# Splitting four two-head key products into eight one-head products

**Profile.** The page is one execution under the profiler, slowest core; times in us unless marked ns, Lnnn a source line. Parts: engine busy times, 40 slices in busy tenths (PEclk is TensorE's granted clock), DMA queues, the critical chain, the costliest instruction groups (busy, mean ns, idle before and its releaser), DMA issues.

```text
span 845.5 us, 17068 instructions
## 1 busy us (share of the span) xinstructions
PE 818.6 (97%) x6668; PEld 707.5 (84%) x6668; DVE 525.3 (62%) x1048; ACT 412.8 (49%) x945; POOL 74.8 (9%) x102
## 2 busy tenths in 40 slices
PE   7999999999999999999999999999999999999995
PEld 6997788888888888778999998888888888887674
DVE  3266365656665557766933566666567676778777
ACT  4234533443544455432324555765666565687710
POOL 3020010000000000000310010001100100121002
PEclk9999999999999999999999999999999999999998
DMA  7632121211423333414143334333332433344113
GB/s 234 151 100 71 50 64 51 70 33 33 146 63 115 90 124 118 157 56 130 57 132 101 114 107 133 101 97 117 120 102 88 128 127 113 115 125 131 57 33 124
DMA packets 67533, 86.25 MB, mean 102 GB/s; under 512 B 6016, under 2 KB 53920, under 8 KB 67456
## 3 DMA queue, kind: packets, MB, share of 16 engines
q1 hardware_dynamic: 63712, 74.47, 28.6%
q0 software_dynamic: 3744, 10.70, 4.0%
HBM read 74.25 MB, written 10.90 MB: 101 GB/s over the span
## 4 chain that ended last, share of the span: by engine, by line
PE 81%; issue 9%; DVE 4%; ACT 3%; POOL 2%; DMA 1%; SPq 0%; DVEq 0%; POOLq 0%; ACTq 0%
PE turn L952 24%; PE pair L952 17%; PE value L952 16%; PE proj L952 15%; PE turn L992 3%; PE turn L1168 2%; PE value L992 1%; POOL rstd L925 1%; PE proj L992 1%; PE proj L1168 1%; DVE w_lo L1598 1%; ACT w_hi L1368 1%; DMA x_sb<-in_x_prompt_dram 1%; DVE probs L1711 0%; PE pair L992 0%
## 5 line engine op out<-in xcount | busy, mean ns | idle before, releaser
L1598 DVE TENSOR_TENSOR w_lo<-stage,w_hi 128x512 fp32r<-128x512 f32 (+1 forms) x136 | 91.8, 682 | 112.0 <-ACT w_hi L1368 111.6
L952 PE MATMUL turn<-w_hi,xT_hi 128*128 128x256 f32 (+2 forms) x348 | 108.7, 312 | 0.9 <-DVE xT_lo L1603 0.6
L952 PE MATMUL turn<-w_hi,xT_lo 128*128 128x256 f32 (+2 forms) x348 | 104.7, 301 | 0.0
L952 PE MATMUL turn<-w_lo,xT_hi 128*128 128x256 f32 (+2 forms) x348 | 104.7, 301 | 0.0
L1368 ACT CAST w_hi<-stage 128x512 fp32r<-128x512 f32 (+1 forms) x144 | 87.5, 616 | 20.8 <-PE value L952 6.5
L952 PEld LDWEIGHTS turn<-w_hi,xT_hi 128*128 128x128 f32 x348 | 66.4, 191 | 3.9 <-DVE x_sb L1841 1.4
L952 PEld LDWEIGHTS turn<-w_hi,xT_lo 128*128 128x128 f32 x348 | 66.3, 191 | 2.5
L952 PEld LDWEIGHTS turn<-w_lo,xT_hi 128*128 128x128 f32 x348 | 66.4, 191 | 2.3 <-issue 0.2
L1711 DVE TENSOR_TENSOR_SCAN probs<-probs 128x512 f32<-128x512 f32 (+4 forms) x80 | 61.5, 801 | 1.6
L1448 ACT ACTIVATE work<-pair,peak 128x512 f32<-128x512 f32 (+4 forms) x80 | 41.0, 516 | 43.4 <-DVE peak L1700 43.3
L952 PE MATMUL proj<-w_hi,xT_hi 128*128 128x256 f32 (+2 forms) x194 | 58.8, 303 | 0.3
(11 more groups left out here) (526 smaller groups left out, 2068.9 us busy)
## 6 DMA issues: line engine op xcount, KB each, us to landing
stage<-in_w_in_odd_dram SPq DMA_DIRECT2D x64, 256.0 KB, 2.7
stage<-in_w_in_even_dram SPq DMA_DIRECT2D x44, 256.0 KB, 2.8
k_c<-in_cache_sb_k_dram SPq DMA_DIRECT2D x32, 256.0 KB, 3.5
v_c<-in_cache_sb_v_dram SPq DMA_DIRECT2D x32, 256.0 KB, 2.9
mlaK<-in_cache_diff_k_dram SPq DMA_DIRECT2D x8, 512.0 KB, 4.3
mlaK<-in_cache_diff_v_dram SPq DMA_DIRECT2D x8, 512.0 KB, 4.8
stage<-in_w_out_even_dram SPq DMA_DIRECT2D x16, 256.0 KB, 2.7
stage<-in_w_out_odd_dram SPq DMA_DIRECT2D x16, 256.0 KB, 2.6
```

Of the source, the lines that this page charges most:

```text
L952: return nc.tensor.matmul(o, l, r, start=first, stop=last)
L1598: v.tensor_tensor(piece(w_lo[:, sec % 2, words]), piece(stage[:, n % STAGES, :]), piece(w_hi[:, sec % 2, words].bitcast(F32)), ALU.subtrac ...
```

**Timings so far.**

| what | before |
|---|---|
| median of three runs | 847.32 us |
| profiled execution, own time | 847.32 us |
| its span | 845.5 us |
| TensorE matmul busy | 818.6 us, 97% |
| VectorE busy | 525.3 us, 62% |
| ScalarE busy | 412.8 us, 49% |
| mean granted TensorE clock | 0.996 of full speed |
| chain that ended last: TensorE's share | 81% |
| TensorE's longest wait, in all | 5.3 us, for `x_prompt` from memory |
| its next longest, in all | 1.2 us, for VectorE's `work` (L1736) |

**Computes.**

```python
q = (_rmsnorm(q_lat, q_g) @ w_uq).reshape(b, s, MLA_HEADS, MLA_QK_DIM)
q_abs = jnp.einsum('bshn,chn->bshc', q[..., :MLA_NOPE_DIM], w_uk)
ckv = _rmsnorm(ckv, kv_g)
...
s = (jnp.einsum('bqhc,bkc->bhqk', q_abs, ckv) + jnp.einsum('bqhr,bkr->bhqk', q_rope, krope)).astype(jnp.float32)
s = jnp.where(_chunk_mask(qpos, kpos), s * (MLA_QK_DIM ** -0.5), NEG_INF)
p = jax.nn.softmax(s, axis=-1).astype(ckv.dtype)
```

**Modification.** Each of the four `kn` jobs becomes two, one for each head. Each uses 64 columns of `w_uk` and fills 64 partitions of a bank of its own, and VectorE takes one copy from each bank. The scores wait for both jobs of their pair.

```diff
         if t < PT_TILES:
-            jobs += [("kn", t)]
+            jobs += [("kn", 2 * t), ("kn", 2 * t + 1)]
...
                 elif kind == "kn":
-                    pair = job[1]
+                    h = job[1]
                     for t in range(PT_TILES):
                         wait_drained(pe, ("latT", t))
                     wait_bank(pe, job)
-                    mm(ps(job)[:, :], w_uk[:, 2 * pair * NOPE:2 * (pair + 1) * NOPE], latT[:, 2, 0:SEQ], True, True).then_inc(done, 1)
+                    mm(ps(job)[0:NOPE, :], w_uk[:, h * NOPE:(h + 1) * NOPE], latT[:, 2, 0:SEQ], True, True).then_inc(done, 1)
...
-                        wait_drained(pe, ("kn", pair))
                         for i in range(2):
+                            wait_drained(pe, ("kn", 2 * pair + i))
                             wait_drained(pe, ("qT", t, i))
...
                 elif kind == "kn":
                     wait_filled(dve, job)
-                    v.tensor_copy(mlaK[0:NOPE, 2 * job[1], :], ps(job)[0:NOPE, :])
-                    v.tensor_copy(mlaK[0:NOPE, 2 * job[1] + 1, :], ps(job)[NOPE:P, :]).then_inc(done, 1)
+                    v.tensor_copy(mlaK[0:NOPE, job[1], :], ps(job)[0:NOPE, :]).then_inc(done, 1)
```

**Predicted.** TensorE was taken to set the pace where the change acts, so four added matmuls of 0.86 us add 3.4 us to about 847.3 us, with nothing won on VectorE or banks: 850.7 us, range 849.6 to 851.6.

**Outcome.** The kernel now needs 0.64% more time.

The changed kernel takes 851.98 us, the median of 4 runs (851.44 to 852.38), beside 847.33 us of the kernel before on the same chip. By these medians it is 4.65 us slower, where 3.4 us was forecast. The record holds five more executions of the changed kernel, outside that median, at 852.11 (the profiled one) to 855.92 us, the last with a mean granted clock of 0.946 where the others had 0.995 to 0.997. The ratio on record is 1.0064, with a 95% interval of 1.0046 to 1.0083; it isn't that of the two medians (1.0055), and on 847.33 us it amounts to 5.4 us, with an interval of 3.9 to 7.0.

What follows compares the result with a forecast made beforehand.

Steps and rivals of the forecast that it cites:

- the direction: Whole kernel: slower by over 0.2%, chance 0.90; within 0.2% 0.08, faster by over 0.2% 0.02.
- what bounds the kernel: From about 65 to 86 us, where the change acts, TensorE sets the pace, busy for all of each stretch read.
- the main term: Key products: four added matmuls, half as wide in stationary columns but each still 0.86 us, 4 x 0.86 = 3.4 us.
- the extra weight loads overlap: Stage of the change: added weight loads cost nothing, as the weight-load engine has over half a microsecond free in each 5 us.
- the bank names of later jobs shift; I expect no wait from it: Jobs before the scores: they get other banks, with no wait expected from it.
- later waits may take up to 1 us back: After the stage: waits set by transfers or engines other than TensorE hide at most about 1 us of the 3.4.

**Why the prediction was right and wrong.**

**Right: the direction, and what bounds the kernel.** It said that TensorE never rests in this stage, so that added matmuls are paid in full. The changed kernel took 851.98 us against 847.33, with a ratio on record of 1.0064 (1.0046 to 1.0083). In the profiled executions, the stage from the first query up-projection (the start of its second bank, the first mark) to the mask matmuls that close the first score grew by 5.58 us, from 37.24 to 42.82 us, and the rest of the kernel behind it took 744.6 us in both.

**Right: the size of the main term.** It said that a product with half the stationary columns takes as long as a whole one, since all 512 tokens still move through, so that four more cost 4 x 0.86 = 3.4 us. With all 128 columns loaded in each of the eight jobs and the turn of the banks set so that the first score's banks have the same holders as before, the stage grew by 3.43 us. With the eight narrow products put in one row, those behind one another took 0.86 us each. So the main cause of the slower kernel is the four added matmuls, 3.43 of the 5.58 us by which the stage grew.

**Wrong: "the extra weight loads overlap".** The load engine did have free time, and that was taken as proof that loads stay hidden; the sum had no term for them. They don't where the stationary width changes from 128 to 64 columns or back: the first wide load behind a narrow product came after 0.81 us of idling, and after 0.24 us when the products were wide. Loading 128 columns in the same eight jobs took 1.19 us off the stage (42.82 to 41.63 us), and putting the eight narrow products in one row, still narrow, took off 1.03 us. The prediction had compared the length of narrow and wide matmuls, which is the same; it should have looked at the step from one kind to the other.

**Wrong: "the bank names of later jobs shift; I expect no wait from it".** Four more jobs move a turn of eight banks by half. The last `vm` product (the values' projection ahead of the first score) then falls into half of the double bank of the first score, and the score waits 0.70 us for ScalarE to copy it out; with the slower start behind the wait that is 0.97 us, for which the sum had no term either. Advancing the turn by four in the kernel before, with nothing else changed, grew the stage by 0.97 us; advancing it in the changed kernel shrank it by 0.96 us.

**Wrong: later waits may take up to 1 us back.** This set the lower end of the range. They took nothing: from the first score to the end it is 744.5 to 744.7 us in all seven profiles.

The sum that was missing two terms is thus 3.43 + 1.19 + 0.97 = 5.59 us, against 5.58 measured in the stage; each of these figures comes from single profiled executions. The medians show 4.65 us, closer to the forecast of 3.4 than the mechanism deserves, and that is luck; the ratio on record amounts to 5.4 us, and its interval of 3.9 to 7.0 us holds both. Between the two profiles the gap is of the start: the changed kernel reached the stage 0.75 us earlier. Nothing there differs between the kernels. The same first mark lies anywhere from 62.11 to 64.43 us in seven profiles (the two kernels and five variants, one each), and the profiles in which TensorE waited longest for `x_prompt` (5.9 us in all, twice) have the two latest marks, those with the shortest wait (4.7 us, twice) the two earliest; as the waits differ by 1.2 us and the marks by 2.3, this wait is not all of it. That this scatter also explains the 0.9 us between the stage and the medians is an inference; the timed runs have no trace to show it. The forecast range ended at 851.6 us, and the median lies 0.4 us beyond it.

**What to carry to other kernels.**

In this stage, where TensorE sets the pace, a float32 product with 512 columns moving took 0.86 us with 64 stationary columns as with 128, so splitting its stationary side doubled the price. A narrow block between wide ones costs its passages on top, here about 0.34 us for one way in and out; putting the narrow ones together or loading them at full width took most or all of that off the stage. Whenever the number of jobs in a rotating set of banks changes, write out who holds the banks at the next fixed meeting point (here the first score) before and after: the shift alone was worth 0.97 us. For differences of 1 us in a kernel of 850, compare the stage between two marks of the traces beside the medians, which here could not tell the variants of the changed kernel apart.

**What the runs showed of the hardware that was not expected.**

- The next weight load, which otherwise starts while the last matmul still runs, waits at a change of stationary width: 0.81 us of idle loading in place of 0.24 us behind a product with 512 columns moving. Narrow behind narrow went on at 0.86 us a product.
- A wait in front of a matmul cost more than its own length: 0.70 us in the row of waits, 0.97 us in the stage.
- The start of the kernel scatters by 2.3 us between profiles of kernels that don't differ up to there (the first query up-projection reaches its second bank at 62.11 to 64.43 us), while everything behind the first score repeats within 0.2 us in 744.6.
